# Choosing the ScalarE table set by name in a two-layer GLA, Fourier and PEER expert step

### What does this kernel compute?

```python
# token mixer
g = log_sigmoid(lr @ w_a + b_a) / 16                    # exponential and logarithm
q_dec = q * exp(cumsum(g)); k * exp(-cumsum(g)); exp(b_last - b)
o = o * rsqrt(mean(o * o) + EPS) * gla_norm
y_gla = (o * silu(r)) @ w_gla_out
merged = sigmoid(z_gla) * y_gla + sigmoid(z_four) * y_four
# expert mixer
w = softmax(top_s)
a = gelu(einsum('nd,nhkd->nhk', x, expert_u[idx]))
out = einsum('nhk,nhkd->nd', w * a, expert_v[idx])
```

### Which lines change?

The helper keeps in a build-time variable what set was asked for last. Ahead of an `Exp` or `Ln` that follows another set it emits a load, by name, of the set that holds both. Gelu still gets its load from the build. Where a wait stands in the program ahead of `af`, the named load comes behind that wait in program order.

```diff
+EXP_LN = "natural_log_exp_and_others"
...
         @block.scalar
         def _(act):
+            table = ["none"]
+
             def af(out, in_, fn, **kw):
+
+                if fn in (ACT.Exp, ACT.Ln) and table[0] != EXP_LN:
+                    nc.scalar.preload_act_table_set(EXP_LN)
+                    table[0] = EXP_LN
+                if fn == ACT.Gelu_apprx_tanh:
+                    table[0] = "gelu"
                 return nc.scalar.activation(out, in_, fn, **kw)
```

### Where does the old version spend its time?

How to read it: one execution, slowest core, us unless ns; L and a number is a source line. 1 busy time by engine, 2 the same in 40 slices (tenths; PEclk the granted TensorE clock), 3 DMA queues, 4 the chain that set the end, 5 groups by cost and what they waited for, 6 DMA issues and landing times.

```text
span 4697.6 us, 44029 instructions
## 1 busy us (share of the span) xinstructions
PE 3877.9 (83%) x11544; PEld 1869.1 (40%) x11544; DVE 3065.3 (65%) x6695; ACT 1730.0 (37%) x4320; POOL 1971.9 (42%) x1618
## 2 busy tenths in 40 slices
PE   5798779979988878888787689899997777777776
PEld 3675444434433333344352345444442222222222
DVE  8727888786576656655667767781456766666654
ACT  2433332313344444454334234231244333333333
POOL 0000556502344344433444434560245556555663
PEclk8799889989999999989999899899999999999999
DMA  8662879957999999999999766892599999999997
GB/s 311 222 210 97 298 277 389 355 205 286 375 410 394 384 384 398 397 397 386 408 392 384 264 232 227 314 375 85 229 366 405 414 421 421 417 412 413 421 413 310
DMA packets 278457, 1585.54 MB, mean 338 GB/s; under 512 B 31296, under 2 KB 38976, under 8 KB 130112
## 3 DMA queue, kind: packets, MB, share of 16 engines
q0 software_dynamic: 229344, 1394.71, 74.6%
q1 hardware_dynamic: 44256, 183.81, 10.5%
q10 hardware_dynamic: 4608, 4.20, 0.3%
HBM read 1577.87 MB, written 4.72 MB: 337 GB/s over the span
## 4 chain that ended last, share of the span: by engine, by line
PE 36%; DMA 25%; issue 9%; DVE 8%; POOL 6%; ACT 5%; DVEq 3%; ACTq 1%; POOLq 0%
PE pair L795 34%; DMA uvbuf<-in_expert_uv,idx_lat 18%; DMA uvbuf_slot<-in_expert_uv,idx_lat 4%; POOL uvbuf L767 4%; ACT L1175 2%; POOL uvbuf_slot L767 2%; DVE acc L1790 1%; DVE uvbuf L1741 1%; DMA uvbuf_low<-in_expert_uv,idx_lat 1%; PE pair L931 1%; ACT diag L1175 1%; DVE ubuf_ctx L1741 1%; DVEq L1784 1%; PE pair L936 1%; DMA vbuf_ctx<-in_expert_v,idx_ctx 1%
## 5 line engine op out<-in xcount | busy, mean ns | idle before, releaser
L795 PE MATMUL pair<-uvbuf,diag 128*128 128x512 f32 x3240 | 1580.3, 625 | 394.8 <-ACT diag L1175 393.4
L767 POOL DMA_INDIRECT uvbuf<-in_expert_uv,idx_lat x810 | 1046.6, 1292 | 1186.0 <-PE pair L795 890.2
L1741 DVE CUSTOM_DVE_ANT_0 uvbuf<-hT,uvbuf 128x1024 f32<-128x1024 f32 x593 | 725.2, 1224 | 592.3 <-DMA uvbuf<-in_expert_uv,idx_lat 580.7
L795 PEld LDWEIGHTS pair<-uvbuf,diag 128*128 128x128 f32 x3240 | 593.9, 197 | 1293.1 <-issue 1279.7
L1175 ACT ACTIVATE gel_lat<-araw_lat 128x1 f32<-128x1 f32 x1024 | 205.1, 200 | 1201.0 <-DVE araw_lat L1741 1197.9
L795 PE MATMUL pair<-hT,slot 128*128 128x512 f32 (+1 forms) x2048 | 575.9, 440 | 21.3 <-DVE hT L1474 15.6
L1175 ACT ACTIVATE diag<-cst,coef_lat 128x128 f32<-128x128 f32 x1024 | 411.2, 402 | 319.6 <-PE pair L795 260.9
L741 POOL DMA_INDIRECT ubuf_ctx<-in_expert_u,idx_ctx x256 | 294.4, 1150 | 487.2 <-DVE araw L1741 307.0
L1175 ACT ACT_TABLE_LOAD x322 | 413.1, 1283 | 45.8 <-DVE mT_lat L1638 15.3
L795 PEld LDWEIGHTS pair<-hT,slot 128*128 128x128 f32 x2048 | 317.4, 195 | 276.9 <-issue 266.4
L795 PE MATMUL pair<-uvbuf_slot,diag 128*128 128x512 f32 x656 | 318.4, 610 | 95.0 <-ACT diag L1175 94.9
(11 more groups left out here) (324 smaller groups left out, 3667.1 us busy)
## 6 DMA issues: line engine op xcount, KB each, us to landing
slot<-in_w_query SPq DMA_DIRECT2D x32, 1024.0 KB, 4.9
modw<-in_w_mod_turned POOLq DMA_DIRECT2D x28, 1024.0 KB, 5.7
slot<-in_w_qk SPq DMA_DIRECT2D x16, 1024.0 KB, 5.8
slot<-in_w_v SPq DMA_DIRECT2D x16, 1024.0 KB, 6.1
slot<-in_w_r SPq DMA_DIRECT2D x16, 1024.0 KB, 7.8
wraw<-in_w_zg SPq DMA_DIRECT2D x32, 512.0 KB, 6.6
wraw<-in_w_zf SPq DMA_DIRECT2D x32, 512.0 KB, 6.7
wraw<-in_w_gla_out SPq DMA_DIRECT2D x32, 512.0 KB, 6.7
```

The costliest lines, as they stand in the source:

```text
L767: pool.indirect_dma_start(uv[buffer][:, :, :].rearrange("p a d -> p (a d)"), None, uv_rows, bass.IndirectOffsetOnAxis(ap=peer[LAT].idx[:, ...
L795: return pe.matmul(out, lhsT, rhs, start=first, stop=last)
L1741: v.tensor_tensor_reduce(rows_of, x, rows_of, 1.0, 0.0, ALU.mult, ALU.add, result).then_inc(done, 1)
```

### What were the times without the change?

| what | value |
|---|---|
| time, median of 3 | 4695.69 us (4691.6 to 4696.73) |
| span of the profiled execution | 4697.6 us |
| that execution's busy share: PE, DVE, POOL, ACT | 83%, 65%, 42%, 37% |
| table loads of ScalarE (all at L1175) | 322, mean 1283 ns, 413.1 us in all |
| chain that ended last: PE, DMA, ACT | 36%, 25%, 5% |
| unnamed pieces "ACT L1175" of the chain, whole span | 2.4% |
| the same, 400 to 750 us, share of that stretch | 2.2% |
| the same, 1700 to 2270 us | 7.2% |
| the same, 2900 to 3500 us | 1.5% |

### Faster or slower?

New time over old: 0.9865, so faster.

The changed kernel takes 4632.27 us (median of 4 runs, 4627.58 to 4639.04), against 4693.92 us before (4 runs): 62 us less. The ratio is put at 0.9865, with a 95% interval of 0.9853 to 0.9878 (the two medians alone give 0.9869). The profiled execution took 4639.04 us, with a span of 4637.3 us.

What follows compares the result with a forecast made beforehand. The prediction took the gather to bound the kernel where loads are thickest; 18 us from the woven stretch and the next, 8 from latent mixers and 6 from the first context mixer made about 32 us less: 4664 us, range 4632 to 4689.

Steps and rivals of the forecast that it cites:

- What the change removes: In a gate step with gelu around it, four loads become two; about 130 to 170 of 322 loads go, 170 to 220 us.
- Where it matters: Latent expert stage with the context mixer woven in, 1110 to 1700 us: gather-bound, DMA engines 96% busy at 386 GB/s.
- the discount for the gather: 1110 to 2270 us: the gather can speed up only from 386 towards 405 GB/s, so 39 us is cut to 18.
- the 39 us: Half of the 78 us of loads put on the chain in the woven stretch and the next 570 us.
- its share of the chain: Unnamed ACT pieces taken as loads on the chain: 37 us in 1110 to 1700 us, 41 us in the next 570.
- The other terms: Latent mixers give about 8 us together; the first context mixer, whose heads are a serial chain, perhaps 6 us.
- The named load behind its wait: Gate steps: the named load follows the wait, adding 1.28 us after data has come; counted with "about half".

### Why was the prediction right in direction and too small?

The kernel was forecast at 4664 us, 32 us faster, and came out at 4632.27 us, 62 us faster and at the very edge of the range.

- **What the change removes** was right: 130 to 170 loads were forecast to go and 155 went; a gate step with gelu around it has two loads in place of four.
- **Where it matters** was right: the latent expert stage with the context mixer woven in. This is the main cause of the outcome. 34 of the 155 removed loads lie there, and that part became 38.8 us shorter. With the change in this part alone the kernel took 4665.34 us against 4698.35 us before. With one load put back at each of the 34 places it was 24 us faster than before instead of 62, and with two loads at each 31 us slower (4673.86 and 4729.05 us). So a load there costs 1.0 to 1.2 us of its 1.28 us, and plain copies of the same length cost as much (4678.22 us). The cause is ScalarE's in-order time between a dot product and the matmuls that free a gather buffer: in one gate step TensorE's wait for the next diagonal matrix fell from 5.62 to 3.14 us.
- **The step that failed is the discount for the gather.** The prediction took half of the loads on the chain in 1110 to 2270 us, 39 us, and cut it to 18 us because "the gather can speed up only from 386 towards 405 GB/s". That limit does not give 18. The stretch and its like in the changed kernel, with 792 latent rows and 2942 matmuls in each (start:end length, busy us and count of PE, PEld, DVE, ACT and POOL, granted clock, DMA share, GB/s):

```profile
1110.00:2270.00 1160.00, 967.15 (x2942) 471.47 (x2941) 705.02 (x1811) 527.35 (x1467) 480.91 (x400) 0.95 0.97 390
1100.00:2222.00 1122.00, 955.81 (x2942) 463.81 (x2940) 705.02 (x1811) 491.75 (x1434) 489.12 (x400) 0.97 0.99 403
```

  From 390 to 405 GB/s would have allowed 43 us in these 1160 us. 38 us came, at a mean of 403 GB/s: the limit, taken at its word, would have cut nothing. Of the missing 30 us this step accounts for 21. Nor was 405 GB/s a ceiling. It was the mean of the last stage, which on the page before has slices of 421 GB/s and a last one of 310 GB/s, where the gather runs out:

```profile
GB/s 311 222 210 97 298 277 389 355 205 286 375 410 394 384 384 398 397 397 386 408 392 384 264 232 227 314 375 85 229 366 405 414 421 421 417 412 413 421 413 310
```

  The second and third of the four tiles of the woven part, which held 29 of its 34 removed loads, went from 390 and 392 to 408 and 414 GB/s, and the share of the DMA engines from 0.97 to 1.00 and 1.01.
- **Luck in the 39 us.** They agree with the 38 us measured, but not for the reason given. In that stretch a third of the loads went (33 of 97) and not half, and each was worth more than its share of the chain had said, 1.15 us instead of 78 us / 97 = 0.8 us.
- **The other terms** were somewhat small. The first context mixer and the start of the latent one gave 10.1 us instead of 6. The latent mixers gave 10.2 us together instead of 8, but all of it in the second layer: in the first, 29 loads went and nothing came off. What makes the two layers differ was not tried, and the record leaves it open. The last stage, where a load by name replaces one by the build, hardly moved (0.9 us); the sum had no term for it.
- **The named load behind its wait** was counted as a cost. The trace shows the exposure (119.7 us of idle time ahead of the named loads, 110.8 us of it in 13 waits for TensorE), but with each load moved ahead of its wait the kernel took 4635.38 us, no less. The idle time was real and not on the path. In the timeline of the changed kernel no named load waits for a semaphore in the woven part, where ScalarE's time counts: nine of the 13 waits for TensorE are ahead of gates of the latent mixers. Four of these nine lie between 743 and 816 us, in the part where 29 removed loads gave nothing.
- **What no run here separates:** TensorE's granted clock rose with the gather, from 0.93 to 0.98 of the full 2.4 GHz level in the third tile of the woven part, and its busy time in the woven part fell from 1233 to 1218 us. With two loads put back at each place the clock was 0.92 and 0.91 in the second and third tile. Whether the clock adds to the gain or fills time that the gather would have taken anyway stays open. So does why the second load with its copy cost 55 us, when the two last 50 us in all, and the first load only 37 us of its 43.6; the intervals of the runs, some 8 us to either side, could cover part of that.

The Trainium skill ("ScalarE: Activation LUTs", section "Table sets: the hidden batching unit") says that a logarithm followed by an exponential needs one load if the set that holds both is used. The trace agrees: in the gate step at 743 us one load serves three activations that took three before. In time, though, the removed loads of one part were worth 1.14 us each and those of another nothing.

### What carries over to other kernels?

Count what a removed instruction is worth by the part that it lies in: before summing loads over the kernel, find the part where the engine's in-order time sets when buffers come back, for there most of it counts (here 1.0 to 1.2 of 1.28 us). When a limit on bandwidth is to discount a gain, work out how much time the limit still allows: here it allowed 43 us and the sum took 18. And look at the slices of the profile before calling a stage's mean a limit: beside a mean of 405 GB/s stood slices of 421. Idle time ahead of an instruction is no price by itself; an edit that moves the instruction ahead of its wait and nothing else tells what it is worth.

### What did the runs show of the hardware that was not expected?

- A switch of the set took its 1.28 us and no more: the load starts within 0.02 us of the end of the activation ahead of it (741.30 + 0.32, then 741.63 us), and the next activation within 0.02 us of the load's end (743.36 + 1.28, then 744.66 us). The Trainium skill ("ScalarE: Activation LUTs", section "What ACT_TABLE_LOAD costs") gives 1283 ns for the load, as measured here, and adds a drain of some 1380 ns to every switch to a different set. By that the 34 switches that went from the woven part would have been worth 90 us, an estimate from that page's figure; the part became 38.8 us shorter. The measurement decides.
- Loading the set that is loaded already takes as long as a switch, 1283 ns in each of the 34 loads that were put back.
- Two requests for a set in a row left a single load in the trace, 34 where 68 had been asked for; with a copy between them there were 68. Whether the build or the engine drops the other is not shown.
